# Expert results summed in PSUM, fixed token slots per expert, and the gate's weights scaled in SBUF

### What does this kernel compute?

```python
def hierarchical_moe(h, w_rg, b_rg, w_re, b_re, w_gate, w_up, w_down):
    ...
    top_v, top_i = lax.top_k(e_in, TOP_K_IN_GROUP)
    top_w = jax.nn.softmax(top_v, axis=-1) * p_grp
    expert_id = g_sel[:, None] * EXPERTS_PER_GROUP + top_i
    combine = jnp.sum(jax.nn.one_hot(expert_id, N_EXPERTS, dtype=jnp.float32) * top_w[..., None], axis=1)
    out = jnp.zeros_like(hf)
    for e in range(N_EXPERTS):
        he = jax.nn.silu(hf @ w_gate[e]) * (hf @ w_up[e])
        out = out + combine[:, e:e + 1] * (he @ w_down[e])
    return out.reshape(shp)

x = x + hierarchical_moe(rms_norm(x, g_ffn), ...)
x = x + jax.nn.sigmoid(rms_norm(x, g_ple) @ w_ple_gate) * (p @ w_ple_proj)
y = rms_norm(x, g_final)
```

### What was edited?

- Slots: expert e has 32 fixed slots of its own. A token's key is 512 e + its rank in the expert + 1, and `gsel` is now 128 slots wide, for one group of four experts, built anew by VectorE for every group.
- Gather: only the first group's tokens are gathered ahead (48 matmuls, 128 wide). During the four turns of a group, PE gathers the next group's, two chunks (12 matmuls) per expert; ScalarE copies them to `xb`.
- Result: the four row quarters of `yb` are multiplied by `sel` (the weight of each token at its slot, built by VectorE per expert, 512 wide), and added into five PSUM banks that start with the residual `xT`. The transposes of `yb`, `ys`, the transposes back, the split and the spreading matmuls are gone.
- Order in a turn on PE: gate and up of e, sums of e-1, transpose of h, gather, down of e.
- The gate: its 4 MB have their own buffer, and their DMA is issued right behind the last expert's `w_down`. ScalarE scales them by the norm's gain, chunk by chunk (16 chunks of 128x512), eight ahead of the squares of x and eight after the root; before, VectorE scaled the activations.
- The routing's counting matmuls ("rank") stand behind seven of the eight embedding products (`pp`), before behind three.

```diff
-        for f in [("pp", k) for k in range(ACC)] + [("rank", 0)] + ...
+        for f in [("pp", k) for k in range(KD - 1)] + [("rank", 0), ("pp", KD - 1)]:
...
+            with sp.Fori(0, E // RING - 1) as i:
                 for j in range(RING):
+                    sp.wait_ge(gu_full, RING * i + (j + 1))
+                    load_gu(RING * i + (RING + j), j, gu_landed[j])
                     sp.wait_ge(y_full, RING * i + (j + 1))
+                    load_d(RING * i + (RING + j), j, d_landed[j])
             for j in range(2):
-                sp.wait_ge(gu_full, E + 1 + j - RING)
-                sp.dma_start(pgw[j][:, :, :], w_pg[:, 512 * j:512 * j + 512]...).then_inc(pgw_landed, 16)
+                sp.dma_start(pgw[:, j, :, :], I["w_ple_gate"][0][:, 512 * j:512 * j + 512]...)\
+                    .then_inc(pgw_landed[j], 16)
...
+            def combine(a):
+                for q in range(2):
+                    for c in range(4):
+                        rows_c = slice(CAP * c, CAP * c + CAP)
+                        pe.matmul(b_moe[c][:, q * TP:(q + 1) * TP], yb[rows_c, q * P:(q + 1) * P], sel[rows_c, a, 0:TP],
+                                  start=False, stop=False)
+                for q in range(2):
+                    last = pe.matmul(b_moe_s[:, q * TP:(q + 1) * TP], yb[:, q * P:(q + 1) * P], sel[:, a, TP:2 * TP],
+                                     start=False, stop=False)
+                return last
...
+                gate_up(s, xb[:, parity, :, CAP * (j % GRP):CAP * (j % GRP) + CAP]).then_inc(gu_full, 1)
+                if first or e > 0:
+                    pe.wait_ge(yb_ready, e)
+                    pe.wait_ge(sel_ready, e)
+                    combine(1 - a).then_inc(moe_full, 1)
+                else:
+                    start_sums()
+                pe.wait_ge(eh_ready, e + 1)
+                turn_h(a).then_inc(ht_full, 1)
...
+                    b = 2 * (j % GRP)
+                    gather(b_gx, (b, b + 1), gsel[:, 1 - parity], P).then_inc(gx_full, 1)
+                pe.wait_ge(d_landed[s], 16 * uses)
+                pe.wait_ge(ht_ready, e + 1)
+                down(a, s).then_inc(y_full, 1)
...
-            for s in range(ST):
-                for j in range(2):
-                    ...
-                    fill(("yn", 2 * s + j), mms)
-            moved(pe, ("yn", 2 * ST - 1))
-            for k in range(KD):
-                ...
-                fill(("mo", k), mms)
+            for c, bk in enumerate((b_moe_s, *b_moe)):
+                pe.matmul(bk[:, 0:1], ident[:, :], zero[:, :], start=False, stop=True).then_inc(sums_full, 1)
...
+            def scale_gate(j):
+                act.wait_ge(pgw_landed[j], 16)
+                for k in range(KD):
+                    act.activation(pgw[:, j, k, :], pgw[:, j, k, :], ACT.Copy, scale=cols[:, k, R_PLE:R_PLE + 1]).then_inc(pg_scaled, 1)
...
+            scale_gate(0)
+            act.wait_ge(x3_dve, 1)
+            act.wait_ge(x3_act, 2)
             for k in range(KD):
...
             act.activation(root[:, :], b_enm[:, 0:T], ACT.Sqrt, bias=eps[:, 0:1], scale=1.0 / D).then_inc(root2, 1)
             load_table(ACT.Sigmoid)
+            scale_gate(1)
...
+            def weigh(a):
+                dve.scalar_tensor_tensor(sel[:, a, :], sl[:, 0, :], scn[:, :], sl[:, 2, :], ALU.is_equal, ALU.mult)
+                return dve.scalar_tensor_tensor(sel_two[:, :], sl[:, 1, :], scn[:, :], sl[:, 3, :], ALU.is_equal, ALU.mult)
```

More of the change, by code:

```diff
@@ L208, in hybrid_step @@
[L208 to L215, removed]
@@ new lines, in hybrid_step @@
+        base[0] = plan["ppr"][1]
+        ios = new("ios", [P, P])
+        r1 = new("r1", [P, 3, 12])
+        kx = new("kx", [P, 3, 2])
+        iow = new("iow", [P, 1])
+        iop = new("iop", [P, 1])
+        xcur = new("xcur", [P, 1])
+        zero = new("zero", [P, 1])
+        scn = new("scn", [P, 1])
+        mine4 = new("mine4", [P, GRP])
+        ioke = new("ioke", [P, E])
+        sg = new("sg", [P, 2, FQ])
+        eh = new("eh", [P, 2, FQ])
+        wlc = new("wlc", [MAXB, 3])
+        xid = new("xid", [P, MAXB])
@@ L310, in hybrid_step @@
             who[f] = "dve" if f[0] == "lg" else "act"
-        for f in [("pp", k) for k in range(ACC)] + [("rank", 0)] + [("pp", k) for k in range(ACC, KD)]:
+        for f in [("pp", k) for k in range(KD - 1)] + [("rank", 0), ("pp", KD - 1)]:
             section_one(f, "dve" if f[0] == "rank" else "act")
[L313 to L317, removed]
+        section("key", "dve", 2)
+        section("xs", "act", 2)
+        section("gate", "dve", 2)
         for m in range(KD + 2):
@@ L853, in _ @@
             pe.wait_ge(wpp_landed, 16)
-            embeddings(range(ACC))
+            embeddings(range(KD - 1))
             pe.wait_ge(m32_ready, 1)
@@ L865, in _, with spread @@
             fill(("rank", 0), mms)
-            embeddings(range(ACC, KD))
-            def gather(j):
-                for k in range(KD):
+            embeddings(range(KD - 1, KD))
+            def spread(name, c):
+                for q in range(2):
                     def mms(bk):
[L871 to L874, removed]
-                        return last
-                    fill(("xs", KD * j + k), mms)
@@ L897, in gate_up, with gather @@
-            def gate_up(s):
+                        for i, (t0, n) in enumerate(TILES):
+                            last = pe.matmul(bk[:, t0:t0 + n], r1[0:n, i, c + q:c + q + 1].to_broadcast([n, P]), ident[0:n, 0:n],
+                                             start=True, stop=True)
+                        return last
+                    fill((name, q), mms)
+            def gather(bk, ks, picks, width):
+                for c, k in enumerate(ks):
+                    for i in range(3):
+                        for q, part in enumerate((hn_hi, hn_lo)):
+                            last = pe.matmul(bk[:, c * width:(c + 1) * width], part[:, i, k * P:k * P + P], picks[:, i, 0:width],
+                                             start=(i == 0 and q == 0), stop=(i == 2 and q == 1))
+                return last
@@ L910, in turn_h, with down @@
                 return last
-            def down(s):
+            def down(a, s):
                 for j in range(2):
                     for c in range(4):
-                        last = pe.matmul(b_y[c * CAP:(c + 1) * CAP, 0:QC], eh[:, s, j * CAP:(j + 1) * CAP], ed[s][:, j, c * QC:(c + 1) * QC],
+                        last = pe.matmul(b_y[c * CAP:(c + 1) * CAP, 0:QC], eh[:, a, j * CAP:(j + 1) * CAP], ed[s][:, j, c * QC:(c + 1) * QC],
                                          start=(j == 0), stop=(j == 1))
@@ L918, in down, with start_sums @@
                 return last
-            def turn_y():
-                for q in range(2):
-                    last = pe.transpose(b_yt[:, q * P:(q + 1) * P], yb[:, q * P:(q + 1) * P], ident[:, :])
-                return last
-            def turn(e, s, uses, gu=True):
+            def start_sums():
+                for c in range(4):
+                    pe.matmul(b_moe[c][:, :], ident[:, :], xT[:, 2 * c:2 * c + 2, 0:TP], start=True, stop=False)
+                pe.matmul(b_moe_s[:, :], ident[:, :], xT[:, :, TP:T].rearrange("p (c q) t -> p q c t", q=2), start=True, stop=False)
@@ L928, in turn @@
+            def turn(e, j, uses, g_next):
+                s, a = j % RING, j % 2
+                parity = j // RING % 2
                 first = not isinstance(e, int)
-                if gu and (first or e < E):
-                    pe.wait_ge(gu_landed[s], 32 * uses)
-                    pe.wait_ge(xb_ready, e + 1)
-                    gate_up(s).then_inc(gu_full, 1)
-                if first or e >= 2:
-                    pe.wait_ge(yb_ready, e - 1)
-                    if first or e >= 3:
-                        pe.wait_ge(ys_ready, e - 2)
-                    turn_y().then_inc(yt_full, 1)
@@ L938, in turn @@
-                if first or 1 <= e <= E:
-                    sd = slot(s - 1)
-                    pe.wait_ge(d_landed[sd], 16 * (uses if s else uses - 1) if first else 16 * ((e - 1) // RING + 1))
-                    pe.wait_ge(ht_ready, e)
-                    down(sd).then_inc(y_full, 1)
-                if first or e < E:
-                    pe.wait_ge(eh_ready, e + 1)
-                    turn_h(s).then_inc(ht_full, 1)
+                pe.wait_ge(gu_landed[s], 32 * uses)
+                if j % GRP == 0 and (first or e > 0):
+                    pe.wait_ge(xb_ready, e)
@@ L955, in _ @@
-            turn(0, 0, 1, gu=False)
-            turn(1, 1, 1)
-            slot_weights()
-            for e in range(2, FIRST):
-                turn(e, slot(e), e // RING + 1)
-                for s in range(ST * (e - 2) // (FIRST - 2), ST * (e - 1) // (FIRST - 2)):
-                    turn_selection(s)
-            with pe.Fori(0, (E - FIRST) // RING) as i:
-                for j in range(RING):
```

(219 more changed lines are left out.)

308 lines of the change are left out of this document (117 added, 191 removed).

### What did one profiled run look like?

One profiled execution on the slowest core, in us unless ns is written; L12 is line 12 of the kernel. 1 busy time (PEld: TensorE's weight loads), 2 busy tenths in 40 slices (PEclk: granted clock), 3 DMA queues, 4 the chain that ended last, 5 costly groups with the idle time before them and its releaser, 6 DMA issues.

```text
span 824.3 us, 15095 instructions
## 1 busy us (share of the span) xinstructions
PE 703.4 (85%) x6200; PEld 582.8 (71%) x6200; DVE 358.5 (43%) x743; ACT 264.6 (32%) x521; POOL 76.1 (9%) x108
## 2 busy tenths in 40 slices
PE   5799999999899998999999986897666576667994
PEld 3699979787787787889999864874444444445872
DVE  3639523375463543885547547821111111114433
ACT  4453634233222323432433442422111111114322
POOL 3000030004003021010000133000000000000210
PEclk9999999999999999999999996998878887888997
DMA  9452434238146184454544229689999999997001
GB/s 277 139 146 77 112 95 128 82 118 279 51 151 220 52 262 160 148 177 132 160 149 140 86 91 417 258 334 417 423 422 421 422 423 422 421 423 280 0 1 64
DMA packets 72147, 176.79 MB, mean 214 GB/s; under 512 B 6355, under 2 KB 51763, under 8 KB 59812
## 3 DMA queue, kind: packets, MB, share of 16 engines
q1 hardware_dynamic: 66516, 155.99, 51.6%
q0 software_dynamic: 5584, 20.15, 7.1%
HBM read 165.15 MB, written 10.97 MB: 214 GB/s over the span
## 4 chain that ended last, share of the span: by engine, by line
PE 62%; DMA 23%; DVE 7%; ACT 5%; issue 1%; SPq 1%; POOL 0%; DVEq 0%; ACTq 0%
DMA egu<-in_w_up_dram 18%; PE bank L578 10%; PE bank L579 10%; PE bank L580 10%; PE bank L1015 4%; PE bank L903 4%; DMA ed<-in_w_down_dram 3%; ACT w_hi L1066 2%; DVE w_lo L1522 2%; PE bank L741 2%; PE bank L671 2%; PE bank L873 2%; PE bank L995 2%; PE bank L647 1%; PE bank L649 1%
## 5 line engine op out<-in xcount | busy, mean ns | idle before, releaser
L1522 DVE TENSOR_TENSOR w_lo<-wring,w_hi 128x1024 fp32r<-128x1024 f32 x84 | 103.8, 1239 | 144.9 <-ACT w_hi L1066 144.6
L1066 ACT ACTIVATE w_hi<-wring 128x1024 fp32r<-128x1024 f32 x84 | 88.4, 1056 | 190.9 <-PE bank L580 190.8
L578 PE MATMUL bank<-h_hi,w_hi 128*128 128x320 f32 x448 | 142.9, 319 | 6.2 <-DVE h_lo L1510 5.2
L903 PE MATMUL bank<-egu,xb 128*32 128x128 f32 x2048 | 86.4, 334 | 66.3 <-DMA egu<-in_w_up_dram 62.3
L579 PE MATMUL bank<-h_lo,w_hi 128*128 128x320 f32 x448 | 139.8, 312 | 0.0
L580 PE MATMUL bank<-h_hi,w_lo 128*128 128x320 f32 x448 | 139.5, 311 | 0.0
L903 PEld LDWEIGHTS bank<-egu,xb 128*32 128x32 f32 x2048 | 73.3, 133 | 72.7 <-issue 45.8
L578 PEld LDWEIGHTS bank<-h_hi,w_hi 128*128 128x128 f32 x448 | 85.4, 191 | 18.0 <-issue 15.4
L579 PEld LDWEIGHTS bank<-h_lo,w_hi 128*128 128x128 f32 x448 | 85.3, 190 | 0.2 <-issue 0.2
L580 PEld LDWEIGHTS bank<-h_hi,w_lo 128*128 128x128 f32 x448 | 85.1, 190 | 0.0
L1926 DVE TENSOR_TENSOR sg<-sg,bank 128x64 f32<-128x64 f32 x32 | 7.1, 221 | 121.0 <-ACT sg L1275 121.0
(11 more groups left out here) (394 smaller groups left out, 1191.3 us busy)
## 6 DMA issues: line engine op xcount, KB each, us to landing
wring<-in_w_in_dram SPq DMA_DIRECT2D x32, 1024.0 KB, 5.7
egu<-in_w_gate_dram SPq DMA_DIRECT2D x32, 1024.0 KB, 23.5
egu<-in_w_up_dram SPq DMA_DIRECT2D x32, 1024.0 KB, 25.6
ed<-in_w_down_dram SPq DMA_DIRECT2D x32, 1024.0 KB, 26.1
cbuf<-in_state_mlstm_C_dram POOLq DMA_DIRECT2D x8, 1024.0 KB, 8.0
out_dram<-cbuf POOLq DMA_DIRECT2D x8, 1024.0 KB, 5.0
wring<-in_w_sout_dram SPq DMA_DIRECT2D x4, 1024.0 KB, 5.0
wring<-in_w_a_dram SPq DMA_DIRECT2D x4, 1024.0 KB, 5.0
```

Source lines behind the costliest of these rows:

```text
L578: pe.matmul(bk[:, 0:T], w[:, k, 0, :], hi[:, k, 0:T], start=(k == 0), stop=False)
L903: last = pe.matmul(b_gu[s][j * CAP:(j + 1) * CAP, 0:2 * FQ], xb[:, s, k, :], egu[s][:, :, k, P * a + q:P * a + P:2], start=(k == 0), stop= ...
L1066: last = act.activation(hi[:, :, c, :], w[:, :, c * P:c * P + P], ACT.Copy)
L1522: last = dve.tensor_tensor(lo[:, :, a], w[:, :, a], hi[:, :, c, :].bitcast(F32), ALU.subtract)
```

### How fast was the old version?

| what | value |
|---|---|
| median of three runs | 827.95 us |
| the profiled execution's own time | 826.08 us |
| its span in the profile | 824.3 us |
| PE busy | 703.4 us, 85% |
| DVE busy | 358.5 us, 43% |
| ACT busy | 264.6 us, 32% |
| DMA, whole span | 176.79 MB, mean 214 GB/s |

### Did it help?

Run time went up by 0.81%.

The changed kernel took 833.03 us in the median of seven runs (829.69 to 834.15), the kernel before 825.8 us in seven (824.11 to 828.35). The ratio is 1.0081, 95% interval 1.0063 to 1.0099: slower by 0.8%, about 7 us. The profiled execution took 831.58 us, its span is 829.7 us.

The account below looks back on a forecast made before the run. The prediction took the expert stage as bound by the weights' DMA, 7.45 us per expert at 422 GB/s. Minus 5 us at the beginning and net 14 at the end made minus 19, from 828 to 809; predicted 810 us, range 799 to 827.

Parts of the forecast that it names:

- The stage stays with the DMA: Expert stage: the weights' DMA, 7.45 us per expert, keeps setting the pace, with PE's turn at or just under it.
- the price of a turn: Expert stage: PE's work per expert, with gate and up, down, transpose, sums and gather, sums to 6.7 to 7.8 us.
- Minus 5 us at the beginning: Start of the expert stage: nearly all of the DMA's 5.9 us idle time in 530:540 goes, minus 5 us.
- Minus 20 us at the end, 6 us given back: Last weights to gate's first matmul: 26.3 us become about 6; given back: scaling 1 us, wait for norm's sum about 5.
- a net of 14 us: End of the stage through the gate: minus 20 us less what scaling and squares give back, net 14 us saved.
- The rival named: Expert stage: gather's weight loads unhidden, about 0.35 us each, PE needs 9 us per expert, 857 us; slower given 0.11.

### Why was the prediction wrong?

It said 810 us (799 to 827), faster; measured were 833.03 us, 0.8% slower.

**Main cause: a step was missing.** The prediction priced TensorE's work per expert, but not its loop. TensorE's expert loop grew from four turns to eight longer ones, and its code, no longer at hand when the loop jumps back, was loaded again: 25 code packets in 560 to 740 us, against 1 before. Written out, the loop brings its code just as much (24 packets) and TensorE doesn't stop in it, so it is the wait at the jump that costs. At each of two jumps TensorE stood still for 5.3 and 2.7 us, 16.0 us in all, with one code packet moving during each of the four stops, and then ran at half clock for a while: one round of eight turns, jump included, lasted 66.4 us (610.43 to 676.87), where eight turns of 6.73 us are 53.8 us. With the loop alone written out the gaps vanished and the kernel took 823.4 us, 0.9991 of the kernel before on its chip; with the skipped block behind the loop gone as well, over which TensorE's jump had then cost 4.9 us, it took 820.4 us, 0.9944 of it. That is 11 us of the miss of 23. The other 12 us are roughly what single traces show below: 3.5 us not won at the beginning, 7.1 us not won at the end, and 1.2 us for slower gate products.

The Trainium skill's page "Runtime: NRT & Kernel Launch", section "Instruction fetch mechanics", says that a taken branch to code outside the current window of two pages forces a DMA fetch before execution goes on. The traces agree on the stop: TensorE stood still for 5.3 us at 610.43 us, and not at all with the loop written out. They don't agree on the window: the page's blocks are of 256 instructions, and the kernel before jumped back over some 690 recorded ones with 1 code packet in 180 us. The same section of the Trainium skill calls the cost of going on from one block to the next "mostly hidden"; the kernel before with all its turns written out took 0.34% more (0.17 to 0.5%), which agrees with "mostly".

**"The stage stays with the DMA": the price of a turn held, the conclusion fell.** In the changed kernel TensorE, not the DMA, set the stage's pace: it never waited for weights there. Its turn was forecast at 6.7 to 7.8 us and measured at 6.7: twelve gather matmuls 1.49 us (forecast 1.5 to 2.6), the 32-row sums in four row quarters 1.08 us and the 128-row ones 1.06 us (forecast 0.9 each). That is under the weights' 7.45 us, but leaves 0.7 us per expert, 5.8 us in a round of eight, to make up for the 12.6 us that each jump cost. With the gather of experts 4 to 27 left out, TensorE's turn was 1.0 us shorter (5.7 us), the gaps of 5.3 and 2.7 us stayed as long, the weights kept 419 GB/s in 600 to 650 us (378 in the changed kernel), and the kernel took 823.4 us, as with the loop written out. So the stops cost time because the change had taken the slack: in the kernel before, TensorE waited for weights 62.3 us in all.

**"Minus 5 us at the beginning": fell.** The prediction let nearly all of the DMA's 5.9 idle microseconds in 530 to 540 us go. In 510 to 540 us the DMA brought 369, 182 and 268 GB/s in the three tens, before 265, 317 and 172. Against 422 GB/s that is 10.6 us of idle DMA in place of 12.1 us, so 1.5 us were won. The gate and up of expert 0 came at 523.9 us (before 525.1), but the products of its gate and up, which VectorE makes, had to wait until 531.1 us: VectorE first worked through the list for overfull experts (523.76 to 528.7 us) and the first token weights (528.96 to 531.1 us), which in the changed program stand ahead of that expert; TensorE meanwhile spent 4.5 us on starting the sums with the residual (525.95 to 530.5 us). The change had put VectorE's two pieces of work on the path; the prediction had only counted TensorE's matmuls.

**"Minus 20 us at the end, 6 us given back": partly right, too large.** The prediction shortened the path from the last weights to the gate's first product from 26.3 us to about 6 (its own terms add up to 5.2) and gave 6 back for scaling and squares. The spreading work did vanish, and the norm's sum did make TensorE wait (4.4 us, on the squares): in the changed kernel the gate's second product began 14.4 us behind the last sums (782.01 against 767.6 us), forecast at about 13. The error is ahead of it. I let only down, copy and sums of the last expert follow the last weights, 3.4 us. In the kernel without jumps, which runs at the weights' pace, gate and up of the last expert start when their weights have landed, at 745.6 us, and its sums end at 755.8 us: its whole turn, with the sums of the expert before, is serial, 10.2 us. The change asks for an expert's gate and up right ahead of its down; before, they were asked for one expert earlier, and only down was left to do when the last weights landed. There the gate's second product starts at 771.0 us, 6.9 us sooner than the 777.9 us before, where a net of 14 us was forecast, and the two products from there on take 9.8 us in place of 8.6, at a granted clock of 0.88.

**The rival named** (gather at 0.35 us per matmul, so 9 us per expert on TensorE and 857 us in all) didn't happen: 0.12 us each. The slower side came by a way that the prediction hadn't named.

### What carries over to other kernels?

Before a loop's body is made longer, count its instructions and look at the code packets in the stage: a body that is reloaded at each backward jump stopped TensorE for 8 us per jump here, and for about half of that (3.9 and 4.7 us, one execution) while the data queues were lightly used. Work put on an idle engine beside a DMA-bound stage is free only while the engine can still catch up after a stop; 0.7 us of slack per turn of 7.45 was too little for two jumps that cost 12.6 us each. In a stage bound by loads, what follows the last load is the whole serial turn of the last item, and what precedes the first one includes the side lists of every engine in its path.

### What did the hardware show that was not expected?

- At a backward jump of its eight-turn loop TensorE stood still for 5.3 us and again for 2.7 us some 44 matmuls on, with the weights' DMA at 418 GB/s. With an eighth of the bytes of gate and up (182 GB/s) it was 3.6 and 0.3 us at one jump, 4.6 and 0.03 at the other, in a single execution.
- The forward jump over a block that is not entered cost 4.9 us with the loop written out and 4.7 us with the gather of experts 4 to 27 left out, where the queues still moved 163 and 201 GB/s in 753.5 to 758.5 us, and nothing in the changed kernel and in the one with an eighth of the bytes of gate and up, where they were nearly empty (6 GB/s in 767.4 to 770 us, 4 GB/s in 756 to 760 us). Whether the queues make that difference was not tried by itself.
- A body of some 690 recorded matmuls and weight loads was not reloaded (1 code packet in 180 us); bodies of some 1,660, 1,860 and 2,060 were (27, 25 and 18 packets). The same work written out brought 24 packets (changed kernel) and 16 (kernel before), and in their written-out turns TensorE never stood still for more than 0.2 us without a wait that the profile names.
